# The two layer norms of a diffusion-transformer block: centring beside the squares, tables loaded ahead, the last tile stored in quarters

**Trace summary.** How to read it: one execution, slowest core, us unless ns; L and a number is a source line. 1 busy time by engine, 2 the same in 40 slices (tenths; PEclk the granted TensorE clock), 3 DMA queues, 4 the chain that set the end, 5 groups by cost and what they waited for, 6 DMA issues and landing times.

```text
span 1575.7 us, 47609 instructions
## 1 busy us (share of the span) xinstructions
PE 1462.5 (93%) x21734; PEld 1107.0 (70%) x21734; DVE 608.6 (39%) x956; ACT 243.0 (15%) x516; POOL 113.9 (7%) x180
## 2 busy tenths in 40 slices
PE   5989999999999999999999997898989999989986
PEld 2137444745886468999996443478989989989973
DVE  4745665665008874676653207400000001001025
ACT  2002000000003555312211003110101000000102
POOL 0002222222000002211200000000000000000000
PEclk9989999999999999899999998899999999999988
DMA  9979999999321000000022942249999999999941
GB/s 357 426 300 371 345 328 353 341 356 324 99 80 55 1 27 34 4 4 4 4 97 71 360 130 92 122 178 390 421 421 419 420 422 421 419 422 422 418 185 53
DMA packets 95979, 382.00 MB, mean 242 GB/s; under 512 B 12946, under 2 KB 45969, under 8 KB 66817
## 3 DMA queue, kind: packets, MB, share of 16 engines
q1 hardware_dynamic: 77266, 313.25, 50.4%
q0 software_dynamic: 18432, 67.12, 11.5%
q10 hardware_dynamic: 176, 0.05, 0.0%
HBM read 378.26 MB, written 2.13 MB: 241 GB/s over the span
## 4 chain that ended last, share of the span: by engine, by line
PE 78%; DMA 13%; DVE 5%; issue 2%; ACT 1%; SPq 0%; DVEq 0%; ACTq 0%
PE bank L1609 19%; PE bank L2128 12%; PE bank L1792 10%; PE bank L2159 9%; DMA arena<-in_exp_w_dram 9%; PE bank L1997 7%; PE bank L1612 4%; DMA arena<-in_mod_w_dram 3%; PE bank L2103 2%; PE bank L2183 2%; PE bank L1578 2%; PE bank L1720 1%; PE bank L1665 1%; PE bank L1685 1%; PE bank L1762 1%
## 5 line engine op out<-in xcount | busy, mean ns | idle before, releaser
L2128 PE MATMUL bank<-arena 128*64 128x80 f32 x8192 | 305.0, 236 | 32.8 <-DMA arena<-in_exp_w_dram 26.5
L2128 PEld LDWEIGHTS bank<-arena 128*64 128x64 f32 x8192 | 299.1, 139 | 36.7 <-issue 35.6
L1609 PE MATMUL bank<-arena 128*128 128x256 f32 (+2 forms) x928 | 299.6, 485 | 1.3 <-ACT arena L727 1.3
L1609 PEld LDWEIGHTS bank<-arena 128*128 128x128 f32 (+1 forms) x928 | 176.4, 190 | 123.6 <-issue 108.9
L1038 DVE SCALAR_TENSOR_TENSOR arena<-arena 128x1024 f32<-128x1024 f32 x128 | 163.3, 1285 | 105.1 <-DMA arena<-in_mod_w_dram 104.5
L1792 PE MATMUL bank<-arena 64*64 64x32 f32 (+2 forms) x5952 | 194.8, 223 | 8.1 <-DVE arena L1325 2.6
L1792 PEld LDWEIGHTS bank<-arena 64*64 64x64 f32 x5952 | 188.3, 137 | 18.1 <-issue 4.7
L1504 DVE TENSOR_TENSOR arena<-arena,bank 128x160 f32<-128x160 f32 x32 | 10.3, 321 | 429.5 <-ACT arena L974 429.5
L2159 PE MATMUL bank<-arena 128*64 128x80 f32 x4096 | 145.7, 233 | 3.5 <-issue 3.5
L2159 PEld LDWEIGHTS bank<-arena 128*64 128x64 f32 x4096 | 143.6, 137 | 4.1 <-issue 4.0
L1997 PE MATMUL bank<-arena 128*128 128x512 f32 x256 | 111.9, 595 | 0.0
(11 more groups left out here) (318 smaller groups left out, 1106.6 us busy)
## 6 DMA issues: line engine op xcount, KB each, us to landing
arena<-in_exp_w_dram SPq DMA_DIRECT2D x192, 1024.0 KB, 10.2
arena<-in_mod_w_dram POOLq DMA_DIRECT2D x128, 512.0 KB, 6.4
arena<-in_mod_w_dram SPq DMA_DIRECT2D x16, 2048.0 KB, 10.2
arena<-in_w_in_dram SPq DMA_DIRECT2D x15, 2048.0 KB, 16.4
arena<-in_w_out_dram SPq DMA_DIRECT2D x12, 768.0 KB, 6.9
arena<-parked_rows SPq DMA_DIRECT2D x1, 4096.0 KB, 15.8
arena<-in_w_out_dram SPq DMA_DIRECT2D x4, 1024.0 KB, 4.7
arena<-in_mla_w_uq_dram SPq DMA_DIRECT2D x1, 3072.0 KB, 10.1
```

The source lines that it names most:

```text
L1609: last = nc.tensor.matmul(bank[n % 8][0:w, 0:t1 - t0], wring[g % 3][:, k, j:j + w], xT[:, k, t0:t1], start=(k == 0), stop=(k == KT - 1))
L2128: last = nc.tensor.matmul(bank[2 * (f // 2) + w][q, (f % 2) * WIN:(f % 2 + 1) * WIN], ering[(2 * (k // 4) + w) % 6][:, k % 4, f * P:(f + 1 ...
```

**Timings so far.**

- time, median of 3 runs: 1584.48 us (1574.46 to 1586.56)
- profiled execution: time: 1577.35 us
- profiled execution: span: 1575.7 us
- granted TensorE clock, mean: 0.969
- PE busy: 1462.5 us, 93%
- DVE busy: 608.6 us, 39%
- ACT busy: 243.0 us, 15%
- chain that ended last, by engine: PE 78%, DMA 13%, DVE 5%, issue 2%, ACT 1%

**Reference program.**

```python
def layer_norm(x, g, b, eps=1e-5):
    xc = x - jnp.mean(x, -1, keepdims=True)
    var = jnp.mean(xc * xc, -1, keepdims=True)
    return xc * lax.rsqrt(var + eps) * g + b

...
mix_l = jnp.concatenate([a_l, b_l, r_l], axis=-1) @ w_out[l]
...
x = layer_norm(ALPHA * x + g1 * mix_l, ln1_g[l], ln1_b[l])
ffn_l = moe(x * (1.0 + sc2) + sh2, router_w, router_b, exp_w1[l], exp_w3[l], exp_w2[l])
x = layer_norm(ALPHA * x + g2 * ffn_l, ln2_g[l], ln2_b[l])
```

**Modification.**

`normed` is parted into `centre` (mean and gain) and `spread` (reciprocal and bias). `centre` is called before `deviation`: for tile 0 of the first norm between the first and the second piece of tile 1, for tile 1 right behind its mean. In the first norm the squares go to a buffer of their own, `squares`, and no longer into `ub`; in the second norm the centred tiles lie in `centred`. ScalarE gets two activations of one element, one with Sigmoid behind the copies of the router's input and one with Sqrt behind the experts. In the second norm the order of VectorE's work around tile 0 changes, and tile 1 is finished and stored in quarters of 512 columns instead of halves of 1,024.

```diff
--- before.py
+++ after.py
@@ -402,6 +402,7 @@
         ln = cols(x0 + 4096, 2, D)
         ub = cols(x0 + 14336, LT, D)
         uT = cols(x0 + 18432, KT, LAT)
+        squares = cols(x0 + 8192, LT, D)
         rw0 = o0 + 2048 + 6 * 2048
         rwt = cols(rw0, KT, N_EXPERTS)
         rbias = cols(rw0 + 256, N_EXPERTS)
@@ -434,7 +435,7 @@
         assert o0 + 14336 <= rw0
         hotg = cols(CONST["lower"][0], LT, PAIRS)
         hot2 = cols(CONST["lower"][0] + 2 * BANK, BANK)
-        lnt = cols(o0, LT, D)
+        lnt, centred = cols(o0, LT, D), cols(o0 + 4096, LT, D)
         hs = cols(CONST["lower"][0], 2, 2, WIN)
         hT = cols(CONST["lower"][0] + BANK, 4, WIN)
         route = cols(CONST["reset"][0], P + PAIRS)
@@ -597,12 +598,11 @@
                 for r in range(1, ROUNDS):
                     with sp.Fori(r * N_EXPERTS, (r + 1) * N_EXPERTS) as n:
                         expert(n, n - r * N_EXPERTS, False)
-            for tt in range(LT):
-                for i in range(2):
-                    cc = slice(D // 2 * i, D // 2 * (i + 1))
-                    sp.wait_ge(sem("done"), 2 * tt + i + 1)
-                    sp.dma_start(t["out"][0, tt * P:(tt + 1) * P, cc], x1[:, tt, cc]).then_inc(sem("stored"), 16)
-            sp.wait_ge(sem("stored"), 32 * LT)
+            for n, (tt, i, w) in enumerate([(0, 0, D // 2), (0, 1, D // 2)] + [(1, i, D // 4) for i in range(4)]):
+                cc = slice(w * i, w * (i + 1))
+                sp.wait_ge(sem("done"), n + 1)
+                sp.dma_start(t["out"][0, tt * P:(tt + 1) * P, cc], x1[:, tt, cc]).then_inc(sem("stored"), 16)
+            sp.wait_ge(sem("stored"), 96)
 
         @block.gpsimd
         def _(pool):
@@ -947,12 +947,13 @@
                                      scale=1.0 / D).then_inc(sem("ln_root"), 1)
 
             for tt in range(LT):
-                ln_moments(tt, tt, ub)
+                ln_moments(tt, tt, squares)
             for n in range(8):
                 act.wait_ge(sem("u_t"), n + 1)
                 nc.scalar.activation(uT[:, 4 * (n % 4):4 * (n % 4) + 4, (n // 4) * P:(n // 4 + 1) * P],
                                      split(bank[n % 4][:, :], 4, P), ACT.Copy).then_inc(
                     sem("u_t_out"), 1)
+            nc.scalar.activation(small[0:1, 526:527], eps[0:1, 0:1], ACT.Sigmoid)
             act.wait_ge(*step("logits"))
             A(nc.scalar.activation(lgT[0:N_EXPERTS, :], bank[4][0:N_EXPERTS, 0:LAT], ACT.Copy), "logits_out")
             act.wait_ge(*step("logits_t"))
@@ -989,6 +990,7 @@
                 with act.Fori(N_EXPERTS, ROUNDS * N_EXPERTS) as n:
                     expert(n, False)
                 act.wait_ge(sem("window"), ROUNDS * N_EXPERTS + 1)
+            nc.scalar.activation(small[0:1, 526:527], eps[0:1, 0:1], ACT.Sqrt)
             for tt in range(LT):
                 ln_moments(2 + tt, tt, lnt)
 
@@ -1361,13 +1363,18 @@
             nc.vector.tensor_tensor(sh2r, sh2r, ub[:, 0], ALU.add)
             V(nc.vector.tensor_tensor(sc2r, sc2r, ln[:, 0], ALU.mult))
 
-            def normed(tt, dst, gain, bias, signals, first=0):
-
-                for i, signal in enumerate(signals, first):
-                    cc = slice(D // 2 * i, D // 2 * (i + 1))
+            def centre(tt, dst, gain, n=2, which=(0, 1)):
+
+                for i in which:
+                    cc = slice(D // n * i, D // n * (i + 1))
                     V(nc.vector.scalar_tensor_tensor(dst[:, cc], x1[:, tt, cc], nmean[:, tt:tt + 1], gain[:, cc],
                                                      ALU.add, ALU.mult))
-                    V(nc.vector.scalar_tensor_tensor(dst[:, cc], dst[:, cc], dev[:, tt:tt + 1], bias[:, cc],
+
+            def spread(tt, dst, src, bias, signals, first=0, n=2):
+
+                for i, signal in enumerate(signals, first):
+                    cc = slice(D // n * i, D // n * (i + 1))
+                    V(nc.vector.scalar_tensor_tensor(dst[:, cc], src[:, cc], dev[:, tt:tt + 1], bias[:, cc],
                                                      ALU.mult, ALU.add), signal)
 
             def moments(n, tt):
@@ -1389,16 +1396,21 @@
                     V(nc.vector.tensor_tensor(ub[:, tt, cc], mix_bank(tt, c)[:, :], g1r[:, cc], ALU.mult), "mix_out")
                     V(nc.vector.scalar_tensor_tensor(x1[:, tt, cc], x1[:, tt, cc], ALPHA, ub[:, tt, cc], ALU.mult,
                                                      ALU.add), "ln_part")
+                    if tt and c == 0:
+                        centre(0, ub[:, 0], sc2r)
                     if tt and c == 1:
                         deviation(0, 0)
-                        normed(0, ub[:, 0], sc2r, sh2r, (None, "u_ready0"))
+                        spread(0, ub[:, 0], ub[:, 0], sh2r, (None, "u_ready0"))
                 if tt == 0:
                     moments(0, 0)
             moments(1, 1)
+            centre(1, ub[:, 1], sc2r)
             deviation(1, 1)
-            normed(1, ub[:, 1], sc2r, sh2r, ("u_half", "u_ready"))
+            spread(1, ub[:, 1], ub[:, 1], sh2r, ("u_half", "u_ready"))
             for tt in range(LT):
-                normed(tt, x1[:, tt], ln[:, 0], ln[:, 1], (None, "ln1_done" if tt else None))
+                for i in range(2):
+                    centre(tt, x1[:, tt], ln[:, 0], which=(i,))
+                    spread(tt, x1[:, tt], x1[:, tt], ln[:, 1], ("ln1_done" if tt and i else None,), first=i)
 
             s_, sb, t1, t2 = rt(1), rt(2), rt(3), rt(4)
             oh1, oh2 = rt(5), rt(6)
@@ -1544,15 +1556,17 @@
             dve.wait_ge(sem("ln2_in"), 32)
             moments(2, 0)
             added(1, 0)
+            centre(0, centred[:, 0], ln2[:, 0])
+            added(1, 1)
             deviation(2, 0)
-            normed(0, x1[:, 0], ln2[:, 0], ln2[:, 1], ("done",), first=0)
-            added(1, 1)
-            normed(0, x1[:, 0], ln2[:, 0], ln2[:, 1], ("done",), first=1)
+            spread(0, x1[:, 0], centred[:, 0], ln2[:, 1], ("done",))
             added(1, 2)
             added(1, 3)
+            spread(0, x1[:, 0], centred[:, 0], ln2[:, 1], ("done",), first=1)
             moments(3, 1)
+            centre(1, centred[:, 1], ln2[:, 0])
             deviation(3, 1)
-            normed(1, x1[:, 1], ln2[:, 0], ln2[:, 1], ("done", "done"))
+            spread(1, x1[:, 1], centred[:, 1], ln2[:, 1], ("done",) * 4, n=4)
 
         @block.tensor
         def _(pe):
```

**Effect.** The edit saved 0.62% of the run time.

| | before | after |
|---|---|---|
| time, median of 7 runs each | 1584.27 us (1574.46 to 1587.92) | 1573.71 us (1563.89 to 1578.68) |
| profiled execution: time | 1577.35 us | 1576.06 us |
| profiled execution: span | 1575.7 us | 1574.4 us |
| granted TensorE clock, mean | 0.969 | 0.969 |

The ratio is 0.9938, with a 95% interval of 0.9913 to 0.9963. Of 1584.27 us that is 9.8 us less, 5.9 to 13.8 us by the interval; the two medians of the table lie 10.56 us apart. The two profiled executions differ by only 1.3 us. So the profiles have to be compared stage by stage, and not by their ends.

What follows compares the result with a forecast made beforehand. Most of the span was put on TensorE and expert-weight loading, both untouched; gains came from two layer-norm stretches where VectorE and ScalarE hold the chain. 1.9 + 2.6 + 1.3 + 2.4 = 8.2 us off 1584.5, predicting 1576 us, range 1567 to 1584.

Steps and rivals of the forecast that it cites:

- Tile 1's two passes beside the squares: First layer norm: tile 1's two VectorE passes needing only the mean run while ScalarE squares; 2.6 us off the chain.
- Tile 0's passes in the gap before the second piece: First layer norm: tile 0's two mean-only passes move into VectorE's gap before tile 1's second piece; about 1.9 us.
- The Sigmoid load ahead of the scores: Router: the Sigmoid table load, 1.28 us on the chain, moves beside the router's matmuls; 1.3 us gained.
- The Sqrt load: Second layer norm at the end: this table load was said to be off the chain already.
- The end: Second layer norm and last store: passes and store save time, about 0.5 us is given back; net 2.4 us.
- passes behind the reciprocal: Second layer norm: two of the last four VectorE passes go beside the squares; 2.6 us gained.
- The last store: End of the kernel: the last store is half as long; some 0.3 us gained.
- the second half of tile 0 in the mean's way: Second layer norm: this work follows the last addition, holding VectorE when the mean is due; about 0.5 us given back.
- everything behind, dispatch and experts, should just start 5.8 us earlier: After the router: later stages just start 5.8 us earlier, the first expert's weights having long landed.
- The forecast's way to a slower kernel: Dispatch matmuls at the lower clock take twice as long, adding 17.6 us: 1594 us; slower by over 1% had chance 0.03.

**Why the prediction was right, and which of its steps missed.**

The main cause of the shorter time is that work of VectorE and a table load of ScalarE left the chain of waits in the two layer norms: 4.08 us between the output projection and the router, 1.28 us at the router's scores and 2.09 us at the end, 7.45 us together. Eight kernels were profiled: before, after, and six more with parts of the change or with another idle gap of TensorE. Each part repeats within 0.06 us in the traces of every kernel that has it, and is absent from every kernel that lacks it. The measured gain is 9.8 us, with an interval of 5.9 to 13.8 us; the forecast was 8.2 us, a time of 1576 us against a measured 1573.71 us.

Point by point:

- Tile 1's two passes beside the squares were put at 2.6 us. From the end of the last addition of the first norm to the end of the last pass there were 9.32 us and are 6.74 us: 2.58 us, as forecast. Tile 0's passes in the gap before the second piece were put at 1.9 us and brought 1.88 us (27.33 to 25.45 us from the first sum to the end of the last addition).
- Left out of the sum: the passes now end 1.3 us apart instead of 2.6 us, so TensorE has all 16 transposes of the tile to make back to back, 3.69 us at a granted clock of 0.50, and ends them 2.42 us behind the last pass instead of 2.04 us. From the last pass to the first router matmul it takes 3.19 us instead of 2.81 us, 0.38 us given back. Hence 4.08 us and not 4.5.
- The Sigmoid load ahead of the scores was put at 1.3 us. With the two table loads alone moved, the stretch from the transposes to the first step on the scores fell from 1.96 to 0.68 us, 1.28 us. The Trainium skill, "ScalarE: Activation LUTs", section "What ACT_TABLE_LOAD costs", states 1283 ns for the load, and the trace's 1.28 us agrees. The same section adds about 1380 ns of draining to each switch; nothing of that order left this stretch, and the measured 1.28 us decides here.
- The Sqrt load was said to be off the chain. With the loads alone moved, the last addition to the end took 12.98 us against 13.00 us before: right.
- The end was put at 2.4 us net and gave 2.07 to 2.09 us in every kernel that has its part, also with the second norm and the stores changed alone. The mis-sized term is the quarters: four passes of 512 columns take 3.11 us where two of 1,024 took 2.6 us. So passes behind the reciprocal shrank by 2.13 us (5.44 to 3.31 us from the reciprocal to the end of the last pass), not 2.6. The last store gave 0.40 us (3.06 to 2.66 us) where 0.3 was expected, and the second half of tile 0 in the mean's way cost 0.39 us where 0.5 was expected; 0.05 us more went between mean and reciprocal. Taken by themselves, the quarters cost 0.51 us of pass time and gave 0.40 us of store, so by an estimate from these rows halves would have been 0.1 us faster; no run kept them.
- The step that failed is "everything behind, dispatch and experts, should just start 5.8 us earlier". The starts did move, but the stages behind did not keep their length. The experts took 480.5 to 482.7 us in the four profiled kernels with the earlier first norm and 479.3 to 479.6 us in the four without it, on average 2 us longer (481.4 against 479.5 us). The loss lies in the first 70 us of the stage, where the weights come at 347 GB/s instead of 363 (345 to 353 in all four with the earlier norm, 359 to 363 in the four without) and TensorE is busy for 59.7 us instead of 62.2 us. Four against four speaks against chance, but the cause is open. The time of the start alone hardly does it: two kernels whose experts started at 1040.15 and 1040.37 us, the first with the earlier norm and the second without, took 480.72 and 479.49 us. The four also share the squares' new buffer, and no run parts it from the earlier norm.
- The forecast's way to a slower kernel was that the dispatch matmuls stay at the lower clock. They did not: they took 30.4 us against 30.7 us. The clock did move, at the choice of experts ahead of them: 0.50 to 0.64 granted in the profile before and 1.00 after, 1.7 us from the scores to the dispatch (17.46 to 15.79 us). That looked like a gain of the change, as the moved table load cuts TensorE's idle gap there from 3.64 to 2.37 us. The runs speak against a rule of that kind. With the gap filled to 1.93 us by matmuls of no use the clock fell all the same (17.18 us), and with only the second norm and the stores changed, so that the gap is 3.64 us as before, it held (15.77 us). So in the traces the clock there isn't settled by the change. Whether the change makes the full clock likelier is open: it was full in all three kernels with the gap at 2.37 us and in one of three with the gap at 3.64 us, one execution each. The Trainium skill, "TensorE: Matmul & The Clock Gate", section "Part 1: The HAM clock gate (the "warmup" mystery)", says that the hardware's watch on activity runs freely and doesn't start anew with a kernel. A long gap that goes now with one level and now with the other agrees with that, though no run here shows the watch itself.

What the sum leaves open: 7.45 us less about 2 us in the experts is 5.5 us, just below the lower end of the measured interval. In the profiled pair the stretch from the first sum of the norm to the end of the span became 6.79 us shorter; part of that gain was clock (1.7 us at the choice of experts, 0.3 us in the dispatch). That the measured 9.8 us lies so near the forecast of 8.2 us is in part luck, as the forecast had neither the loss in the experts nor these gains. How much of the remaining difference of the medians is clock, and how much the stage ahead of the change, wasn't separated: the first sum of the norm came between 937.5 and 947.9 us in eight profiled executions whose programs up to there do the same work.

**What to carry to other kernels.**

A step of a normalisation that needs only the mean can run on one engine while another makes the variance; what it is worth is the pass time on the chain, if the buffer it writes is not the one that the squares are thrown into. A table that the next function needs can be loaded by an activation of one element while the engine waits for something else, and it pays exactly where the load stood on the chain (1.28 us at the scores, nothing at the end). Where executions differ by more than the change is worth, compare a stretch that starts and ends at the same two instructions: such stretches repeated here to 0.06 us, where whole times scattered by 13 us.

**What the runs showed of the hardware.**

- A VectorE pass over 128x512 elements with a scalar per partition takes 0.75 us, one over 128x1024 takes 1.28 us. Halving the pass so leaves 0.22 us of fixed time (2 x 0.75 - 1.28), which is most of the 0.5 us that the four quarters gave back of what the earlier passes had won (3.11 us against 2.60 us).
- The granted clock after an idle gap of TensorE is no function of the gap's length in these traces: full after 2.37 us (three executions), half after 1.93 us and after 4.08 us, and after 3.64 us half in two executions and full in one.
- The expert stage keeps its DMA engines busy throughout (share 1.01) at 420 to 421 GB/s for 370 us, and yet lost part of what the earlier start had won in the 70 us ahead of them: 363 GB/s there before, 347 after.
